# The expert loop of a routed mixture begins six turns early, over the end of the output projection

## The chip, the cores and the metric

The kernel runs on one core of a Trainium2 chip. The time is device microseconds of one execution; three runs of the kernel before gave 644.03, 645.91 and 646.73 us, median 645.91 us.

## The reference, cut to what matters

One encoder layer over 512 tokens of width 1024, in float32. Every token goes to two of sixteen experts.

```python
h = rmsnorm(x, norm_mix); proj = h @ w_in                 # retention and attention heads from proj
x = x + mix @ w_out                                       # the output projection
h = rmsnorm(x, norm_ffn)
# group = argmax(h @ w_rg) of 4; in it, top 2 of 4 experts by h @ w_re; weights by softmax
for each token, for its 2 experts e:
    hid = silu(h @ w_gate[e]) * (h @ w_up[e])             # 1024 -> 512
    moe += weight * (hid @ w_down[e])                     # 512 -> 1024
x = x + moe
x = x + sigmoid(rmsnorm(x, norm_ple) @ w_ple_gate) * (p @ w_ple_proj)
out = rmsnorm(x, norm_final)
```

## The kernel before, in words

All engines run programs written out by hand and meet at semaphores. The input projection, the heads and the output projection come first. The output projection (L1574 to L1589) has 16 steps m on TensorE: 24 products with weights split into a high and a low part (three_pass, L1371 to L1373), then the transposes of step m-1 (x1_transpose, L1542) and the router's logits of step m-2 (L1555). Each of the two waits for what another engine makes of the step before: the transposes for VectorE's sum x1_add, the logits for ScalarE's copy x1T_ready (wait L1552). Ahead of its products a step waits for a free bank (L1568).

Then the routing. VectorE (route) finds experts, slots and tables; TensorE helps it with two products of ranks and 16 of slot rows, turns p, and keeps itself busy between them with products of ones (kept_warm, L1580). GpSimd gathers the rows of the first two blocks (L677), once rows_ready is up. The last table, step_code (L1066), holds a code for each block of 64 slots: which pair of weight buffers it uses and how often they have been loaded.

The experts' work is 20 blocks for the inputs used. Gate and up weights lie in a ring of three buffers, down weights in one of four. A block of 64 slots is two groups of 32 that may belong to two neighbouring experts, so there are six variants of the gate/up product (three of 32 pairs of weight load and product, three of 64) and eight of the down (four of 16, four of 32). TensorE's loop (L1664) runs one turn per block; a turn reads a code from step_code (code_of, L1662), walks an If/Else chain (one_of, L1608) to the variant of gate_up, then does the same for down of the block before:

```python
with pe.If(number == pair):
    products((pair // 2, (pair + 1) // 2 % n))
if pair + 1 < 2 * n:
    with pe.Else():
        one_of(products, number, n, pair + 1)
```

The first two codes match no variant. Turn 0 therefore walks both chains to their ends, waits for table_ready and runs eight warming products (L1669 and after); turn 1 has the first gate/up product (L1634), turn 2 the second and the first down (L1654).

SP's queue asks for the weights: experts 0 and 1 during the output projection; expert 2's gate and up behind the rows of h and p; down 3 when the rows of h are stored (s_h2), down 2 when the tables and p's transposes are ready; then for each expert from 3 on (load_gu L590, load_dn L593) one half when gu_half_done says that the first half of the old buffer is used up, the other at gu_done, the next down at dn_done.

## Time and profile before

| what | value |
|---|---|
| median of three runs | 645.91 us |
| the profiled execution, its own time | 644.0 us |
| span of its trace, first to last instruction | 642.2 us |
| TensorE busy, mean granted clock | 578.1 us (90%), 0.964 |
| VectorE, ScalarE, GpSimd busy | 288.5, 186.8, 72.0 us |
| output projection, from its first transposes to its last | 231 to 280 us |
| routing, to the table step_code | 280 to 300 us |
| expert loop on TensorE, first to last product | 318 to 570 us |
| share of the chain that ended last | TensorE 70%, DMA 14%, VectorE 7%, "issue" 4% |

Times in the trace are from the span's first instruction. A wait called "issue" is one in which the engine waited for nothing that the profile shows. TensorE's queue (PEldq in the rows) is its sequencer: it reads registers, compares, branches and waits for semaphores, and hands weight loads and products to the array. Its own instructions are not counted as busy, but the source view of a line lists them with their durations in ns. q8 is a queue that moves instructions.

### The profile page before, as it was taken

The numbers are of one execution on the slowest core, as the hardware profiler recorded it, in microseconds if no ns is written. First come the engines' busy times: TensorE is split into PE (matmuls) and PEld (weight loads), VectorE is DVE, ScalarE is ACT, GpSimd is POOL, SyncE is SP. The second block draws the span as 40 slices with busy tenths as digits, with TensorE's granted clock in tenths as the row PEclk, the third lists the DMA queues.
The fourth block names the chain that finished last, engine by engine and source line by source line (L and its number), as shares of the span: only waits on it lengthen the run. The fifth ranks groups of instructions, "written<-read, shape, count | busy, mean of one in ns | idle before, by whom it ended". The sixth has DMA issues, their size and how long they took to land.

```text
span 642.2 us, 9631 instructions
## 1 busy us (share of the span) xinstructions
PE 578.1 (90%) x3460; PEld 379.6 (59%) x3461; DVE 288.5 (45%) x627; ACT 186.8 (29%) x414; POOL 72.0 (11%) x111
## 2 busy tenths in 40 slices
PE   9999999999999999995489999997997776888994
PEld 8988877878989999995223223232232221235883
DVE  4521365456254333275135454543532333565753
ACT  5622255546443543331000000000000000343774
POOL 0000000000000000002113223232232222210000
PEclk9999999999999999989599999998997889989998
DMA  9852213212120159569278999999999999715001
GB/s 309 216 213 86 79 54 131 66 63 70 67 66 31 36 217 423 214 222 420 100 278 338 421 417 421 419 420 421 421 420 420 422 421 412 278 65 231 33 34 65
DMA packets 45586, 151.52 MB, mean 236 GB/s; under 512 B 8296, under 2 KB 27632, under 8 KB 35056
## 3 DMA queue, kind: packets, MB, share of 16 engines
q1 hardware_dynamic: 41520, 139.77, 55.5%
q0 software_dynamic: 3744, 11.02, 4.4%
q8 instruction: 22, 0.36, 0.2%
q10 hardware_dynamic: 288, 0.27, 0.2%
q14 instruction: 12, 0.10, 0.0%
HBM read 141.61 MB, written 9.45 MB: 235 GB/s over the span
## 4 chain that ended last, share of the span: by engine, by line
PE 70%; DMA 14%; DVE 7%; issue 4%; ACT 2%; SPq 2%; DVEq 0%
PE bank L1634 15%; DMA ring_gu<-in_w_up 13%; PE bank L1371 13%; PE bank L1373 12%; PE bank L1372 12%; PE bank L1654 8%; PE bank L1453 2%; PE bank L1426 2%; DVE ple_lo L1302 2%; SPq L590 1%; PE bank L1467 1%; DMA gmix<-in_norm_mix 1%; PE bank L1555 1%; PE bank L1436 1%; PE bank L1591 1%
## 5 line engine op out<-in xcount | busy, mean ns | idle before, releaser
L1634 PE MATMUL bank<-ring_gu,rowsT 128*64 128x512 f32 (+1 forms) x800 | 151.1, 623 | 25.5 <-DMA ring_gu<-in_w_up 21.1
L1634 PEld LDWEIGHTS bank<-ring_gu,rowsT 128*64 128x64 f32 (+1 forms) x800 | 45.9, 132 | 128.8 <-issue 102.4
L885 ACT ACTIVATE silu_g<-bank 128x256 f32<-128x256 f32 x20 | 7.7, 385 | 247.1 <-PE bank L1634 247.1
L1654 PE MATMUL bank<-ring_dn,hidT 128*64 128x512 f32 (+1 forms) x400 | 74.2, 604 | 4.5 <-DVE hidT L1256 4.2
L1275 DVE STREAM_TRANSPOSE rowsT<-rows 128x512 f32<-128x512 f32 x21 | 23.4, 1113 | 115.4 <-PE bank L1634 109.5
L1084 DVE TENSOR_TENSOR w_lo<-w_raw,w_hi 128x2048 fp32r<-128x2048 f32 x17 | 39.0, 2292 | 76.8 <-ACT w_hi L751 65.0
L1256 DVE STREAM_TRANSPOSE hidT<-hid 32x128 f32<-32x128 f32 x160 | 64.2, 402 | 1.9
L1371 PE MATMUL bank<-w_hi,hT_hi 128*128 128x256 f32 x192 | 55.4, 289 | 0.8 <-issue 0.6
L1373 PE MATMUL bank<-w_hi,hT_lo 128*128 128x256 f32 x192 | 54.3, 283 | 0.0
L1372 PE MATMUL bank<-w_lo,hT_hi 128*128 128x256 f32 x192 | 54.3, 283 | 0.0
L1654 PEld LDWEIGHTS bank<-ring_dn,hidT 128*64 128x64 f32 (+1 forms) x400 | 22.3, 128 | 54.1 <-issue 54.1
L1371 PE MATMUL bank<-hT_hi,w_hi 128*128 128x512 f32 x128 | 50.9, 398 | 0.4 <-issue 0.4
L1372 PE MATMUL bank<-hT_lo,w_hi 128*128 128x512 f32 x128 | 49.9, 390 | 0.0
L1373 PE MATMUL bank<-hT_hi,w_lo 128*128 128x512 f32 x128 | 49.9, 390 | 0.0
L677 POOL DMA_INDIRECT rows<-h_rows,src_now x40 | 38.3, 957 | 21.9 <-POOL src_now L670 12.7
L1371 PEld LDWEIGHTS bank<-w_hi,hT_hi 128*128 128x128 f32 x192 | 36.7, 191 | 2.5 <-issue 2.4
L677 POOL DMA_INDIRECT rows<-h_rows,src_row x4 | 3.9, 969 | 294.4 <-DVE src_row L1044 293.5
L1372 PEld LDWEIGHTS bank<-w_lo,hT_hi 128*128 128x128 f32 x192 | 36.8, 192 | 0.0
L1373 PEld LDWEIGHTS bank<-w_hi,hT_lo 128*128 128x128 f32 x192 | 36.8, 191 | 0.0
L1267 DVE COPY y_blk<-bank 128x512 f32<-128x512 f32 x20 | 13.8, 692 | 46.0 <-PE bank L1654 43.8
L751 ACT ACTIVATE w_hi<-w_raw 128x2048 fp32r<-128x2048 f32 x17 | 32.4, 1906 | 0.1
L1371 PEld LDWEIGHTS bank<-hT_hi,w_hi 128*128 128x128 f32 x128 | 24.0, 188 | 8.5 <-issue 3.8
(218 smaller groups left out, 906.0 us busy)
## 6 DMA issues: line engine op xcount, KB each, us to landing
ring_gu<-in_w_gate SPq DMA_DIRECT2D x32, 1024.0 KB
ring_gu<-in_w_up SPq DMA_DIRECT2D x32, 1024.0 KB
ring_dn<-in_w_down SPq DMA_DIRECT2D x16, 2048.0 KB, 19.6
w_raw<-in_w_in SPq DMA_DIRECT2D x13, 1024.0 KB, 5.0
w_raw<-in_w_out SPq DMA_DIRECT2D x4, 1024.0 KB, 4.9
ple_gate_raw<-in_w_ple_gate SPq DMA_DIRECT2D x4, 1024.0 KB, 30.4
yg<-y_rows SPq DMA_DIRECT2D x8, 512.0 KB, 7.2
xr<-in_x SPq DMA_DIRECT2D x4, 512.0 KB, 8.8
```

What stands on the lines that cost most here:

```text
L677: pool.indirect_dma_start(out=rows[buf][:, g, :], out_offset=None, in_=h2_rows, in_offset=rows_of).then_inc(s_rows[buf], 16)
L751: nc.scalar.activation(w_hi[u % 2][:], w_raw[u % 2][:], ACT.Copy).then_inc(hi_done, 1)
L1084: V.tensor_tensor(w_lo[u % 2][:], w_raw[u % 2][:], w_hi[u % 2][:].bitcast(F32), ALU.subtract).then_inc(lo_done, 1)
L1256: last = V.transpose(hidT[(2 * q + h) * GRP:(2 * q + h + 1) * GRP, :, g * GRP:(g + 1) * GRP], hid[c * GRP:(c + 1) * GRP, h * P:(h + 1) * P ...
L1267: V.tensor_copy(y_blk[buf][:], b_dn[:]).then_inc(y_ready, 1)
L1275: V.transpose(rowsT[:].rearrange("p k (g s) -> p g k s", g=2), rows[buf][:].rearrange("p g (d k) -> p g k d", k=KD)).then_inc(xT_ready, 1)
L1302: V.scalar_tensor_tensor(ple_lo[q][:, k, :], ple_gate_raw[:, k, q * HALF:(q + 1) * HALF], gple[:, k:k + 1], ple_hi[q][:, k, :].bitcast(F32 ...
L1371: T.matmul(o, w_of(w[0], k), m_of(m[0], k), start=(k == 0), stop=False)
L1372: T.matmul(o, w_of(w[0], k), m_of(m[1], k), start=False, stop=False)
L1373: last = T.matmul(o, w_of(w[1], k), m_of(m[0], k), start=False, stop=(k == KD - 1))
L1634: last = T.matmul(b_gu[q * BLK + t:q * BLK + t + n, :], rowsT[:, k, t:t + n], ring_gu[s][:, :, k, q * UC:(q + 1) * UC], start=(k == 0), st ...
L1654: last = T.matmul(b_dn[q * BLK + t:q * BLK + t + n, :], hidT[:, kf, t:t + n], ring_dn[s][:, kf, q * (D // 2):(q + 1) * (D // 2)], start=(k ...
```

## The change

The loop on TensorE gets six turns ahead of the real ones. Early turns 0 to 4 run the last five steps of the output projection (out_step 11 to 15), early turn 5 runs everything between projection and loop (routed), the wait for the table and its warming products included. The first seven entries of step_code come from a constant table; code 15 (NONE) passes a chain by, and the codes 6, 7, 8 of gate/up and 8, 9 of down are markers: entries of the chains without a product, put behind the second, fourth and sixth gate/up variant and behind the fourth and eighth down variant. The number of turns is no register any more but is read in every turn (turn_limit), since the loop begins before it is known. On SP, down 2 and down 3 are asked for behind the landing of the first two blocks' rows; before, down 3 was asked ahead of it.

```diff
-CODE_DN, CODE_GU_LOADS, CODE_DN_LOADS = 8, 128, 1024
-NO_GU, NO_DN = 2 * N_GU, 2 * N_DN
+CODE_DN, CODE_GU_LOADS, CODE_DN_LOADS = 16, 256, 2048
+GU_ORDER = [0, 1, 6, 2, 3, 7, 4, 5, 8]
+DN_ORDER = [0, 1, 2, 3, 8, 4, 5, 6, 7, 9]
+NONE = 15
+EARLY = 6
+EARLY_CODES = [(NONE, NONE), (6, NONE), (7, NONE), (8, 8), (NONE, 9), (NONE, NONE), (NONE, NONE)]
+TURNS = 32
...
@@ SP @@
-            sp.wait_ge(s_h2, 16 * (NT + 1))
-            load_dn(3)
-
             sp.wait_ge(table_ready, 1)
             sp.wait_ge(p_T, D_PLE // P)
+            for buf in range(ROW_BUFS):
+                sp.wait_ge(s_rows[buf], 32)
             load_dn(2)
+            load_dn(3)
...
@@ VectorE, routing @@
+                V.tensor_scalar(turn_limit[:], steps_r[:, N_EXPERTS - 1:], EARLY + 1 - ROUND, None, ALU.add)
...
-                V.scalar_tensor_tensor(step_code[:, 2:2 + MAX_BLOCKS], turns[1][:], float(CODE_DN_LOADS - 2 * N_DN * CODE_DN), code[1][:],
+                V.scalar_tensor_tensor(step_code[:, EARLY + 1:EARLY + 1 + MAX_BLOCKS], turns[1][:], float(CODE_DN_LOADS - 2 * N_DN * CODE_DN), code[1][:],
...
@@ VectorE, ahead of the first scores @@
+            dve.wait_ge(s_const, 16)
+            V.tensor_copy(step_code[:, 0:EARLY + 1], early_codes[0:1, 0:EARLY + 1]).then_inc(early_ready, 1)
+            V.tensor_copy(turn_limit[:], early_codes[0:1, EARLY + 1:EARLY + 2]).then_inc(early_ready, 1)
...
@@ TensorE @@
-            for m in range(NT * OUT_UNITS):
+            def out_step(m):
...
-            x1_transpose(NT * OUT_UNITS - 1)
-            logits(NT * OUT_UNITS - 2)
-            logits(NT * OUT_UNITS - 1)
+            for m in range(NT * OUT_UNITS - (EARLY - 1)):
+                out_step(m)
...
+            def routed():
+                x1_transpose(NT * OUT_UNITS - 1)
+                logits(NT * OUT_UNITS - 2)
+                logits(NT * OUT_UNITS - 1)
...
+                pe.wait_ge(rows_ready, 1)
+                pe.wait_ge(table_ready, 1)
+                kept_warm(8)
+
+            def early_turn(turn, t=0):
+
+                with pe.If(turn == t):
+                    if t < EARLY - 1:
+                        out_step(NT * OUT_UNITS - (EARLY - 1) + t)
+                    else:
+                        routed()
+                if t < EARLY - 1:
                     with pe.Else():
-                        one_of(products, number, n, pair + 1)
+                        early_turn(turn, t + 1)
+
+            def one_of(products, number, order, n):
+
+                with pe.If(number == order[0]):
+                    if order[0] < 2 * n:
+                        products((order[0] // 2, (order[0] + 1) // 2 % n))
+                if len(order) > 1:
+                    with pe.Else():
+                        one_of(products, number, order[1:], n)
...
-                one_of(products, code % CODE_DN, N_GU)
+                number = code % CODE_DN
+                with pe.If(number < NONE):
+                    one_of(products, number, GU_ORDER, N_GU)
...
-                one_of(products, code // CODE_DN % (CODE_GU_LOADS // CODE_DN), N_DN)
+                number = code // CODE_DN % (CODE_GU_LOADS // CODE_DN)
+                with pe.If(number < NONE):
+                    one_of(products, number, DN_ORDER, N_DN)
...
-            with pe.Fori(0, MAX_BLOCKS + 2) as turn:
-                with pe.If(turn < total + 2):
-                    with pe.If(turn < total + 1):
-                        gate_up(turn, code_of(turn + 1))
-                    down(turn, code_of(turn))
-                    with pe.If(turn < 1):
-                        pe.wait_ge(table_ready, 1)
-                        kept_warm(8)
+            pe.wait_ge(early_ready, 2)
+            with pe.Fori(0, EARLY + MAX_BLOCKS + 1) as turn:
+                limit = pe.value_load(turn_limit[0:1, 0:1], min_val=EARLY + 1, max_val=EARLY + 1 + MAX_BLOCKS)
+                with pe.If(turn < limit):
+
+                    step = (turn + (TURNS + 1 - EARLY)) % TURNS
+                    with pe.If(turn + 1 < limit):
+                        gate_up(step, code_of(turn + 1))
+                    down(step, code_of(turn))
+                    with pe.If(turn < EARLY):
+                        early_turn(turn)
```

What stands in lines "..." of routed is what stood between the last logits and the loop before, unchanged.

TensorE's order, first where the loop begins. Before, the slot rows' products, p's transposes and eight warming products stand ahead of it (ISA rows are register operations):

```order
L1591 MATMUL bank<-blk_rows,slot_oh 128x56 x16
L1599 MATMUL bank<-small,p_sb 128x128 x8
L1580 MATMUL bank<-ones 128x128 x8
L1604 TENSOR_LOAD cum_i
L1604 ISA x2
L1664 UNCONDITIONAL_BRANCH
L1664 ISA
L1665 COMPARE_AND_BRANCH
L1666 REGISTER_ALU
L1666 COMPARE_AND_BRANCH
L1662 ISA
L1662 TENSOR_LOAD step_code
```
Now it begins behind the logits of step 10 (the file is longer ahead of it, so L1634 before is L1664 now, L1608 is L1637, L1662 is L1696, L1580 is L1592):

```order
L1555 MATMUL bank<-small,xr 128x128 x2
L1568 MATMUL bank<-w_r,x1T_162 128x20 x2
L1699 UNCONDITIONAL_BRANCH
L1700 TENSOR_LOAD turn_limit
L1700 ISA x2
L1701 COMPARE_AND_BRANCH
L1704 REGISTER_ALU
L1704 COMPARE_AND_BRANCH
L1696 ISA
L1696 TENSOR_LOAD step_code
L1696 ISA x2
L1672 REGISTER_ALU
```
Behind the branch there is one more read in each turn (turn_limit). The slot rows' products have moved to the end of the loop's body, into the last arm of a chain of turns (L1626) that begins behind the down's chain:

```order
L1637 UNCONDITIONAL_BRANCH
L1707 COMPARE_AND_BRANCH
L1626 COMPARE_AND_BRANCH
L1384 MATMUL bank<-w_hi_51,mix_d_62 128x256
L1385 MATMUL bank<-w_lo_53,mix_d_62 128x256
L1386 MATMUL bank<-w_hi_51,mix_d_63 128x256
```
The steps of the output projection that stood in a row now stand in arms of that chain, each behind the walks of a turn.

SP's order, between the rows of h and the loop's first requests, with the waits. Before:

```order
L608 DMA h_rows<-h_55 128x1024 [waits h2_ready] x4
L611 DMA p_sb<-in_p 128x4x256
L590 DMA ring_gu_156<-in_w_gate 128x2048
L590 DMA ring_gu_156<-in_w_up 128x2048
L590 DMA ring_gu_156<-in_w_gate 128x2048
L590 DMA ring_gu_156<-in_w_up 128x2048
L593 DMA ring_dn_160<-in_w_down 128x4096 [waits h2_stored]
L593 DMA ring_dn_159<-in_w_down 128x4096 [waits p_transposed,block_tables_ready]
L597 TENSOR_LOAD cum_i
L597 ISA x2
```
Now:

```order
L618 DMA h_rows<-h_55 128x1024 [waits h2_ready] x4
L621 DMA p_sb<-in_p 128x4x256
L600 DMA ring_gu_157<-in_w_gate 128x2048
L600 DMA ring_gu_157<-in_w_up 128x2048
L600 DMA ring_gu_157<-in_w_gate 128x2048
L600 DMA ring_gu_157<-in_w_up 128x2048
L603 DMA ring_dn_160<-in_w_down 128x4096 [waits block_rows_loaded0,block_rows_loaded1,p_transposed,block_tables_ready]
L603 DMA ring_dn_161<-in_w_down 128x4096
L607 TENSOR_LOAD cum_i
L607 ISA x2
```
Down 3 (the last of the four ring buffers) has moved behind down 2, and the first of them waits for the rows of both buffers too.

## Rows read from the trace of the kernel before

**Rows 1.** The page: the span; DMA busy tenths in 40 slices.
```profile
span 642.2 us, 9631 instructions
DMA  9852213212120159569278999999999999715001
```
**Rows 2.** The chain that ended last, 299 to 330 us: start, us, what.
```profile
299.81 0.18 DVE step_code L1066
300.00 14.19 issue
314.19 3.77 PE bank L1580 x16
317.96 7.93 PE bank L1634 x32
```
**Rows 3.** Source view of L1608, TensorE's queue, three stretches: count, min/median/max ns, starts.
```profile
L1608 PEldq COMPARE_BRANCH  x5: 215/251/5217, 299.0 to 300.3; - x5
L1608 PEldq COMPARE_BRANCH  x2: 226/1624/3022, 306.8 to 307.1; - x2
L1608 PEldq COMPARE_BRANCH  x3: 207/213/2455, 311.0 to 313.8; - x3
```
**Rows 4.** DMA view, instruction queue: packets, MB, share; 225-282, 0-316, 0-585 us.
```profile
q8 instruction: 4, 0.07, 0.5%
q8 instruction: 20, 0.33, 0.5%
q8 instruction: 20, 0.33, 0.2%
```
**Rows 5.** Source view, control of the loop in TensorE's queue: single turns, and L1604.
```profile
L1662 PEldq FUSED_REGOPS  x2: 52/107/162, 357.0 to 357.5; - x2
L1608 PEldq ALU_OP  x1: 46/46/46, 357.8 to 357.8; - x1
L1608 PEldq COMPARE_BRANCH  x1: 169/169/169, 367.5 to 367.5; - x1
L1608 PEldq COMPARE_BRANCH  x9: 68/200/219, 373.4 to 376.4; - x9
L1608 PEldq FUSED_REGOPS  x1: 116/116/116, 374.4 to 374.4; - x1
L1604 PEldq TENSOR_LOAD <-cum_i x1: 495/495/495, 296.5 to 296.5; - x1
```
**Rows 6.** Output projection: two pitches (chain), a wait of TensorE's queue, the last transposes (timeline).
```profile
258.25 0.36 PE bank L1555 x4
261.79 0.36 PE bank L1555 x4
L1568 PEldq EVENT_SEMAPHORE  x1: 51/51/51, 260.0 to 260.0; - x1
279.81 0.44 PE L1542 MATMUL bank<-small,xr 128*128 128x128 f32 x2
```
**Rows 7.** The timeline of TensorE inside the loop: start, us, work [idle before].
```profile
366.64 3.64 PE L1654 MATMUL bank<-ring_dn,hidT 128*32 128x512 f32 x32 [0.31 <-issue]
370.76 7.09 PE L1634 MATMUL bank<-ring_gu,rowsT 128*64 128x512 f32 x32 [0.48 <-issue]
438.23 5.34 PE L1634 MATMUL bank<-ring_gu,rowsT 128*32 128x512 f32 x32 [3.08 <-DMA ring_gu<-in_w_up]
```
**Rows 8.** By stretch: length, five engines busy, clock, DMA share, GB/s.
```profile
260.00:265.00 5.00, 5.00 (x45) 5.00 (x44) 0.42 (x1) 0.78 (x3) 0.00 (x0) 1.00 0.91 381
340.00:400.00 60.00, 58.41 (x396) 17.80 (x394) 28.92 (x62) 2.06 (x6) 19.74 (x29) 1.00 1.00 414
```
**Rows 9.** Timeline of VectorE and of SP's queue: first rows turned, first requests of the loop.
```profile
305.85 1.09 DVE L1275 STREAM_TRANSPOSE rowsT<-rows 128x512 f32<-128x512 f32 x1 [5.86 <-DMA rows<-h_rows,src_row]
322.47 0.33 SPq L590 DMA_DIRECT2D ring_gu<-in_w_gate  x1
338.47 0.33 SPq L593 DMA_DIRECT2D ring_dn<-in_w_down  x1
```

More of the change, by code:

```diff
@@ L260, in trunk @@
         (ident, tri, iota4, first_slots, grp_marks, ring_marks, minus_slot, pair_rows,
-         row_offset) = [small[:, a:a + w] for a, w in zip(starts, widths)]
+         row_offset, early_codes) = [small[:, a:a + w] for a, w in zip(starts, widths)]
         subln_b = at("subln_b", 98.25, [P, P])
@@ L1580, in kept_warm @@
                     T.matmul(b_proj[2][:, 0:P], ones[:], ones[:], start=True, stop=True)
-            pe.wait_ge(x1_add, NT * OUT_UNITS)
-            kept_warm(14)
-            pe.wait_ge(member_ready, 1)
-            T.matmul(b_rank[:, 0:80], ones[:], prefix[:].rearrange("p i e -> p (i e)"), start=True, stop=False)
-            T.matmul(b_rank[:, 0:64], tri, member[:, 1:].rearrange("p i e -> p (i e)"), start=False, stop=True).then_inc(rank_done, 1)
-            kept_warm(14)
-            for w in range(2):
-                pe.wait_ge(slot_oh_ready, 1 + w)
-                for n in range(2 * NT):
-                    last = T.matmul(b_rows[w],
-                                    slot_oh[:, n, :], blk_rows[:, w, n, :],
-                                    start=(n == 0), stop=(n == 2 * NT - 1))
-                last.then_inc(rows_done, 1)
@@ L1596, in _ @@
-            pe.wait_ge(s_pple, 16)
-            for c in range(D_PLE // P):
-                for t in range(NT):
-                    last = T.transpose(b_score[c][:, t * P:(t + 1) * P], p_sb[:, t, c * P:(c + 1) * P], ident)
-                last.then_inc(p_T, 1)
-            kept_warm(8)
-            pe.wait_ge(rows_ready, 1)
-            total = pe.value_load(cum_i[0:1, N_EXPERTS - 1:N_EXPERTS], min_val=N_EXPERTS // 2, max_val=MAX_BLOCKS)
-            def one_of(products, number, n, pair=0):
-                with pe.If(number == pair):
-                    products((pair // 2, (pair + 1) // 2 % n))
-                if pair + 1 < 2 * n:
-                    with pe.Else():
-                        one_of(products, number, n, pair + 1)
+            def routed():
+                x1_transpose(NT * OUT_UNITS - 1)
+                logits(NT * OUT_UNITS - 2)
+                logits(NT * OUT_UNITS - 1)
+                pe.wait_ge(x1_add, NT * OUT_UNITS)
+                kept_warm(14)
+                pe.wait_ge(member_ready, 1)
+                T.matmul(b_rank[:, 0:80], ones[:], prefix[:].rearrange("p i e -> p (i e)"), start=True, stop=False)
+                T.matmul(b_rank[:, 0:64], tri, member[:, 1:].rearrange("p i e -> p (i e)"), start=False, stop=True).then_inc(rank_done, 1)
+                kept_warm(14)
+                for w in range(2):
+                    pe.wait_ge(slot_oh_ready, 1 + w)
+                    for n in range(2 * NT):
+                        last = T.matmul(b_rows[w],
+                                        slot_oh[:, n, :], blk_rows[:, w, n, :],
+                                        start=(n == 0), stop=(n == 2 * NT - 1))
+                    last.then_inc(rows_done, 1)
+                pe.wait_ge(s_pple, 16)
+                for c in range(D_PLE // P):
+                    for t in range(NT):
+                        last = T.transpose(b_score[c][:, t * P:(t + 1) * P], p_sb[:, t, c * P:(c + 1) * P], ident)
+                    last.then_inc(p_T, 1)
+                kept_warm(8)
+                pe.wait_ge(rows_ready, 1)
+                pe.wait_ge(table_ready, 1)
+                kept_warm(8)
@@ L1618, in column_tiles, with gate_up @@
                 return [(q, g * GRP, GRP, slots[g]) for g in range(2) for q in range(2)]
-            def gate_up(turn, code):
+            def gate_up(step, code):
                 loads = code // CODE_GU_LOADS % (CODE_DN_LOADS // CODE_GU_LOADS)
                 def products(slots):
-                    pe.wait_ge(xT_ready, turn)
-                    pe.wait_ge(hid_ready, turn)
+                    pe.wait_ge(xT_ready, step)
+                    pe.wait_ge(hid_ready, step)
                     for k in range(KD):
@@ L1639, in products, with down @@
                     last.then_inc(gu_done, 1)
-                one_of(products, code % CODE_DN, N_GU)
-            def down(turn, code):
+                number = code % CODE_DN
+                with pe.If(number < NONE):
+                    one_of(products, number, GU_ORDER, N_GU)
+            def down(step, code):
                 loads = code // CODE_DN_LOADS
                 def products(slots):
-                    pe.wait_ge(hidT_ready, turn)
-                    pe.wait_ge(y_ready, turn)
+                    pe.wait_ge(hidT_ready, step)
+                    pe.wait_ge(y_ready, step)
                     pe.wait_ge(s_dn[slots[0]], 16 * loads + 16)
```

12 lines of the change are left out of this document (7 added, 5 removed).

## Prediction

> **What bounds the kernel now.** I read the page first: DMA is fully busy over the expert loop from about 340 us on, with a hole ahead of it [rows 1]. The chain that ended last puts a name to that hole: behind the block table (step_code, written by VectorE at 300.0) come 14.19 us of "issue", in which TensorE waits for nothing that the profile names, then the eight warming products, and the first gate/up product begins at 317.9 [rows 2]. The source view of L1608, the If/Else chain of product variants, tells what its queue did: in turn 0, whose code matches no variant, most comparisons take 0.2 us, but three take 5.22, 3.02 and 2.46 us, 10.7 in all [rows 3]. The instruction queue q8 moved 16 KB fetches in that time, about one per 250 instructions (four over the sixteen output steps from 225 to 282, at 62 instructions a step), twenty up to 316 us and still twenty up to 585, behind the loop [rows 4]. So the first walk brings the loop's code in, and after it the code stays.
>
> The rest of the turn is work of the queue itself. From one turn I read: reading and decoding a code takes 0.8 us (first operation at 357.0, next one at 357.8); seven skipped variants between 374.5 and 376.4 make 0.27 us each; the way from the end of a down (367.5) to the next gate/up takes 3.2 us with two skips, of which the short mixed down covered all but 0.48 us [rows 5, 7]. The queue issues quickly: 32 pairs of the mixed down, which began at 366.6, were all issued by 367.5 [rows 5, 7]. In the loop this hides behind products. In the output projection a step lasts 3.54 us and there the queue is free again 1.4 us into it: step 10's products begin at 258.6, behind the transposes of 258.25, and by 260.0 all of them are issued, since the first wait of step 11 (L1568) passes then [rows 6]. So **some 2 us per step is the cover for anything that is added to the queue there.**
>
> **The change, part by part.** *Taken away:* after the table there remain the eight warming products' issue (0.5 us), a loop branch, the read of the limit, the read of a code, comparisons and waits: 3.8 us. The first gate/up then starts 3.8 us after the table instead of 17.9, so 14.1 us are won. That product itself took 7.93 us against 7.09 for a later one [rows 2, 7], since TensorE had just stood still; with the gap gone I take 0.9 more. **Gain 15.0.**
>
> *Added, the early turns.* Each of the six reads three values: two codes at 0.8 us, and the limit, which has no index, at 0.7 (the like read of L1604 takes 0.495 us before its decoding [rows 5]); the loop branch, comparisons and arithmetic add about 1.5, and matches 0.36. To that come the taken branches at 0.27 us, counted from the two orders and from the table of early codes: turn 0 skips 2 gate/up variants, leaves that chain and skips the down chain (4 in all); turn 1 has 8, turn 2 has 12, turn 3 has 9, turn 4 has 15 (nine skipped entries of the down chain and four of the chain of turns among them), turn 5 has 7. That gives 5.2, 6.3, 7.4, 6.6, 8.2 and 5.9 us ahead of the step that each turn ends in. Issuing a step takes some 1.2 us (between the 1.0 us of the mixed down and the 1.4 above). Since 1.2 + 6.3 is more than 3.54, the queue sets the pace from here: step 11 starts at 260.1 + 5.2 = 265.3, step 12 at 272.8, step 13 at 281.4, step 14 at 289.2, step 15 at 298.6, and the last transposes at 305.7 where before they stood at 279.81 [rows 6]. **Cost 25.9.** Everything of the routing hangs on them, so none of it is hidden.
>
> *Moved: the fetches.* The loop now also holds five steps (310 instructions) and the routing (some 290); by 250 a fetch it is about seven fetches long. Its early turns jump far ahead: in turn 0 to the down chain, to the chain of turns, and to the loop's end. I take three fetches on demand, as before, one of them while DMA is 0.91 busy with the first experts' weights [rows 8]: 3.5 + 3.0 + 3.0. The ends are nothing (if the next piece always comes in time) and 5.2 us each, 15.7. **Cost 9.5.** I take the middle because the blocks between are brought by being next in line, as three of the first walk's jumps show that did not stall.
>
> *The loop's real turns* get the read of the limit and two comparisons, 1.2 us, and up to 0.5 for skipped markers. Under a plain down, 3.6 us of products, there was 0.7 us to spare, so 0.5 to 1 us shows per turn. From 340 to 400 us DMA is at 1.00 while TensorE is busy 58.4 of 60 us, and from 438 it waits for weights [rows 8, 7]; there the delay costs nothing. It shows in the first three and the last three turns: **cost 3.**
>
> *Downs 2 and 3 behind the first rows.* The first rows landed at 305.8, at the end of those 4 MB [rows 9], 5.9 us after VectorE began to wait. Asked behind them, I let the rows land within 3 us of the gathers, before the first gate/up at 303.8 of the old clock; if they did not move, 3.2 us would be lost. The two downs then take 10 us (4 MB at 414 GB/s [rows 8]) out of what was a hole. The first request of the loop came 4.6 us after the first product's start and the next down 20.6 after it [rows 2, 9]; 10 us of downs and 10 us of expert 3's gate/up fit between, so the stream of weights keeps its distance to TensorE. Nothing for or against.
>
> The eight columns of the constant table, two copies on VectorE in the projection and one more small operation in the routing (0.18 us, as step_code's [rows 2], ahead of its wait for the row sums) are hidden.
>
> Sum: 25.9 + 9.5 + 3.0 - 15.0 = **+23.4 us**. The profiled execution took 644.0 us (span 642.2) and would take 667.4; the median, 645.9, stands 1.9 above it, so I predict **669 us**.
>
> **What the skill says.** The trace first: the loop of some four fetches ran from 316 to the end with no fetch at all [rows 4]. The Trainium skill ("Runtime: NRT & Kernel Launch", Instruction fetch mechanics) gives TensorE 128 KiB in 16 KiB blocks, and says too that there are only two lines, so that a taken branch outside them always fetches. By the two lines the old loop would have fetched in every turn, so the trace contradicts them; the 128 KiB it does not contradict. By that size, an estimate from the page: eight blocks, and the new loop's seven plus the one behind it would fill them exactly.
>
> **Rivals.** *A. Fetches on every turn (0.08).* If seven blocks and the one that follows don't fit, the loop's first block goes each time its last is entered, and each real turn stalls 2.5 to 3.0 us. The down covers none of it any more, so a turn goes from the 10.7 us of a gate/up and a down [rows 7] to about 13.9; its 20 turns make +64, or +35 where DMA's 12.2 us per block (16 experts of 6.3 MB over 20 blocks at 414 GB/s) hides part: 700 to 735 us. For it speaks only the size; before, five blocks stayed.
>
> *B. The walk is hidden (0.09).* If the queue runs so far ahead of the array that the early turns' 5 to 8 us hide behind queued products, only the gain and the loop's cost are left: 645.9 - 15.0 + 3 = **634 us, faster**. The point is a cover of 5 us per step. Against it stand the 2 us of [rows 6] and the 0.48 us gap that 3.2 us already left behind a down [rows 7].
>
> *C. The walk shows, the fetches don't (0.17):* 669 - 9.5 = 660 us.
>
> *D. The visits don't bring the code.* If a jump over a piece brings only where it lands, pieces never touched in the early turns are fetched in the first real ones, at 3 us each. That moves three stalls and adds perhaps three: up to 678, inside my range.
>
> **The numbers.** The forecast with its spread (655 to 682) has 0.60, C 0.17, A 0.08, B 0.09, a cancelling of both halves 0.04 (a quarter of it faster), slower still by other ways 0.02. The range 648 to 692 leaves out A, B and part of the last two. About 0.5% is what a measurement of this kernel tells from no change. Faster 0.10, same 0.03, slower 0.87.
>
> **What would show it.** The 15.5 us of "issue" ahead of the warming products gone, and the first gate/up product within 4 us of the table. The last five output steps 7 to 9 us apart instead of 3.54, with idle time "issue" before each; a granted clock at its lower level there would not matter. Comparisons of 2.5 to 5 us in turn 0 and nowhere later, and q8 with no fetch inside the real turns. It is wrong if the steps stay under 5 us apart, if long comparisons come back in real turns, or if TensorE waits for weights of experts 2 and 3.

## The result, and the profile after

| | before | changed |
|---|---|---|
| median | 645.81 us (4 runs, 644.03 to 646.73) | 682.07 us (4 runs, 680.16 to 682.75) |
| ratio | | 1.056, 95% interval 1.0529 to 1.0591 |
| span of the profiled execution | 642.2 us | 680.4 us |
| TensorE busy, mean granted clock | 578.1 us, 0.964 | 589.4 us, 0.946 |

The change makes the kernel slower by 36.3 us. The direction was right and the time lies in the range of 648 to 692; the forecast, +23.4 us or 669 us, was too small.

The page of the changed kernel: span, TensorE's busy tenths, its clock and DMA in 40 slices of 17 us.

```profile
span 680.4 us, 9987 instructions
PE   9999999999999994456879988999989777878995
PEclk9999999999999998676798998999999988969998
DMA  9841311132101396011769999999999999715001
```

Slices 16 to 19 (255 to 323 us) are new: TensorE is busy for about half of the time, at a lower clock, and from the second of them on DMA, which has brought the first experts' weights, moves next to nothing.

The chain through that stretch (start, us, what):

```profile
262.15 12.52 issue
274.67 0.55 PE bank L1384
280.54 6.63 issue
287.17 0.55 PE bank L1384
293.58 3.44 issue
297.02 0.55 PE bank L1384
302.07 4.26 issue
311.51 4.94 issue
316.45 0.55 PE bank L1384
323.19 1.80 issue
324.98 0.66 PE bank L1555 x2
```

Before, every step took 3.54 us, and the last transposes stood at 279.81 [rows 6]. Now steps 11 to 15 begin at 274.67, 287.17, 297.02, 306.32 and 316.45, each behind idle time that the profile calls issue, and the last transposes stand at 324.98, 45.2 us later.

TensorE's queue in the same stretch, source view (count, min/median/max ns, starts): the chain of variants, the comparison that jumps over the down's chain, the arms of early turns, all in turns 0 and 1; and the chain of variants again in all real turns.

```profile
L1637 PEldq COMPARE_BRANCH  x4: 68/226/5811, 262.6 to 263.3; - x4
L1692 PEldq COMPARE_BRANCH  x2: 226/2159/4092, 270.1 to 286.1; - x2
L1626 PEldq COMPARE_BRANCH  x2: 71/1741/3411, 274.4 to 277.4; - x2
L1637 PEldq COMPARE_BRANCH  x227: 63/200/218, 347.5 to 598.0; - x114
```

The first three rows hold the three long comparisons of the first walk, 5.81, 4.09 and 3.41 us, as [rows 3] has them for the kernel before. The fourth: no comparison of the real turns took more than 218 ns. The instruction queue agrees, with 20 fetches up to 283 us and still 20 up to 620:

```profile
q8 instruction: 20, 0.33, 0.5%
q8 instruction: 20, 0.33, 0.2%
```

The timeline from the table to the first gate/up product:

```profile
344.60 0.17 DVE L1076 SCALAR_TENSOR_TENSOR step_code<-turns,code 1x25 int32<-1x25 f32 x1
346.40 1.10 DVE L1288 STREAM_TRANSPOSE rowsT<-rows 128x512 f32<-128x512 f32 x1 [1.63 <-issue]
348.09 2.37 PE L1664 MATMUL bank<-ring_gu,rowsT 128*64 128x512 f32 x10 [1.15 <-DVE rowsT L1288]
```

The table stands at 344.77 and the first gate/up at 348.09, 3.3 us later, where before it was 17.9 [rows 2]. The first rows are turned 1.6 us behind the table, where before it was 5.85 [rows 9]. So what the change is for, it does.

TensorE's waits inside the loop, changed kernel and then the kernel before (us in total, times, longest):

```profile
PE bank L1384 <- issue: 32.7, 7, 12.5
PE bank L1664 <- issue: 13.8, 11, 2.5
PE bank L1664 <- DMA ring_gu<-in_w_up: 12.5, 6, 3.8
```

```profile
PE bank L1634 <- DMA ring_gu<-in_w_up: 21.1, 10, 4.1
PE bank L1634 <- issue: 2.4, 4, 0.8
```

From the first gate/up on the distance to the kernel before grows: 30.2 us at the first (348.09 against 317.89 in the timeline), 42.8 at the eleventh (467.44 against 424.67). Most of that is the issue time ahead of gate/up products, 13.8 us instead of 2.4 (the first row, 32.7 us, is that of the output projection's products). Then TensorE comes into the part where it waits for weights, those waits are 12.5 us instead of 21.1, and the distance falls to 32.8 us at the seventeenth and 33.5 at the last down.

Behind the loop 4.7 us more are lost. The last down and the first product behind the loop, changed and before:

```profile
597.88 6.62 PE L1686 MATMUL bank<-ring_dn,hidT 128*64 128x512 f32 x16 [4.22 <-DVE hidT L1269]
606.49 15.67 PE L1720 MATMUL bank<-ple_proj,pT 128*128 128x512 f32 x32 [1.99 <-issue]
```

```profile
564.38 5.35 PE L1654 MATMUL bank<-ring_dn,hidT 128*64 128x512 f32 x16 [4.20 <-DVE hidT L1256]
569.66 14.00 PE L1681 MATMUL bank<-ple_proj,pT 128*128 128x512 f32 x32
```

And the source view of what the queue does between them, a read of the limit in the changed kernel, a comparison in the one before:

```profile
L1700 PEldq TENSOR_LOAD <-turn_limit x5: 305/306/321, 598.9 to 604.6; - x5
```

```profile
L1665 PEldq COMPARE_BRANCH  x5: 214/214/214, 565.4 to 568.4; - x5
```

In both kernels the loop goes on for five turns that hold no block. Before they took 0.74 us each (comparisons at 565.4 to 568.4) and were over under the last down. Now each also reads the limit and takes 1.4 us (reads from 598.9 to 604.6); with the read of total behind the loop the queue comes out at 606.4, 2.0 us behind the last down, and the 32 products behind it run partly at a lower clock (15.67 us instead of 14.00, granted clock 0.89 instead of 1.00). A further 1.3 us lie in the last down itself (6.62 us instead of 5.35, granted clock 0.55 instead of 0.68). It stands behind the same 4.2 us of waiting for hidT in both kernels, and the reads, which come while it runs, don't explain it; why the clock rose later there is open.

The account of the profiled executions, 680.4 against 642.2:

| part | forecast | measured |
|---|---|---|
| to the last transposes | 25.9 + 9.5 | +45.2 |
| last transposes to the start of the first gate/up | -14.1 | -15.0 |
| from there to the start of the last down | +3.0 - 0.9 | +3.3 |
| from there to the end | 0 | +4.7 |
| sum | +23.4 | +38.2 |

(The profiled executions are 38.2 us apart, the medians 36.3.)

### The profile page after: what moved, and what is told of

Its sections match the earlier page's. It is cut to its first block, busy times and chain, and to the rows that moved or that the text cites. A ratio compares the mean times of both kernels' runs of the same rounds, so it can differ in the third digit from the quotient of the medians.

```text
span 680.4 us, 9987 instructions
## 1 busy us (share of the span) xinstructions
PE 589.4 (87%) x3460; PEld 393.9 (58%) x3461; DVE 289.0 (42%) x629; ACT 187.0 (27%) x414; POOL 71.9 (11%) x111
## 4 chain that ended last, share of the span: by engine, by line
PE 79%; issue 9%; DMA 5%; DVE 4%; ACT 2%; SPq 1%; DVEq 0%; POOL 0%; ACTq 0%; POOLq 0%
PE bank L1664 19%; PE bank L1384 13%; PE bank L1385 12%; PE bank L1386 12%; PE bank L1686 10%; DMA ring_gu<-in_w_up 5%; PE bank L1720 2%; PE bank L1466 2%; PE bank L1439 2%; PE bank L1392 1%; SPq L600 1%; PE bank L1480 1%; PE bank L1568 1%; PE bank L1592 1%; PE bank L1449 1%
## 5 line engine op out<-in xcount | busy, mean ns | idle before, releaser
L1664 PE MATMUL bank<-ring_gu,rowsT 128*64 128x512 f32 (+1 forms) x800 | 148.9, 617 | 29.5 <-issue 13.8
L1664 PEld LDWEIGHTS bank<-ring_gu,rowsT 128*64 128x64 f32 (+1 forms) x800 | 49.4, 130 | 128.0 <-issue 109.3
L1288 DVE STREAM_TRANSPOSE rowsT<-rows 128x512 f32<-128x512 f32 x21 | 23.4, 1113 | 102.0 <-PE bank L1664 100.4
L1384 PE MATMUL bank<-w_hi,mix_d 128*128 128x256 f32 x64 | 21.9, 343 | 31.8 <-issue 31.8
L1280 DVE COPY y_blk<-bank 128x512 f32<-128x512 f32 x20 | 13.8, 692 | 49.1 <-PE bank L1686 49.1
L1237 DVE TENSOR_TENSOR xr<-bank,xr 128x256 f32<-128x256 f32 x16 | 6.7, 423 | 65.6 <-PE bank L1386 65.6
```

Of the source, the lines that this page charges most:

```text
L1280: V.tensor_copy(y_blk[buf][:], b_dn[:]).then_inc(y_ready, 1)
L1288: V.transpose(rowsT[:].rearrange("p k (g s) -> p g k s", g=2), rows[buf][:].rearrange("p g (d k) -> p g k d", k=KD)).then_inc(xT_ready, 1)
L1384: T.matmul(o, w_of(w[0], k), m_of(m[0], k), start=(k == 0), stop=False)
L1664: last = T.matmul(b_gu[q * BLK + t:q * BLK + t + n, :], rowsT[:, k, t:t + n], ring_gu[s][:, :, k, q * UC:(q + 1) * UC], start=(k == 0), st ...
```

## The experiments

Twelve experiments ran, e6 on the same kernel as e3. The diffs are against the kernel before or the changed kernel, as said. Ratios are to runs of the kernel before on the same chip, whose median was 645.3 to 645.9.

### e1: turn 0 taken out of the kernel before

```diff
+            pe.wait_ge(table_ready, 1)
+            kept_warm(8)
-            with pe.Fori(0, MAX_BLOCKS + 2) as turn:
+            with pe.Fori(1, MAX_BLOCKS + 2) as turn:
...
-                    with pe.If(turn < 1):
-                        pe.wait_ge(table_ready, 1)
-                        kept_warm(8)
```

> The kernel before with its turn 0 taken out: table_ready and the eight warming products stand ahead of the loop, which begins at turn 1, whose first gate/up product lies right behind the loop's header. Theory (the 14.2 us behind the table are a first walk through code that was not there, and it can lie under products): the first gate/up starts about 3.5 us behind the table or when the first rows are turned, whichever is later, so at about 307 instead of 317.9; the long comparisons (two or three, 8 to 11 us together) come behind gate/up 0 and mostly under its 7 us; the second gate/up near 318 to 321 instead of 327.9. Total 635 to 639. Rival (the fetches have to be paid on TensorE wherever they stand): second gate/up at 326 or later and 643 to 646. Rival (the stream of weights sets the end): first gate/up early, but TensorE waits longer for ring_gu from 420 us on, 642 to 646.

Measured: 647.8 us, ratio 1.0034 (1.0008 to 1.0060). TensorE's timeline and the chain of variants between the first two gate/ups:

```profile
306.01 8.78 PE L1634 MATMUL bank<-ring_gu,rowsT 128*64 128x512 f32 x32 [3.85 <-DVE rowsT L1275]
328.78 9.44 PE L1634 MATMUL bank<-ring_gu,rowsT 128*64 128x512 f32 x32 [13.98 <-issue]
L1608 PEldq COMPARE_BRANCH  x12: 68/218/4863, 310.4 to 328.3; - x12
```

The first gate/up came at 306.0 as expected. The three long comparisons, 3.5, 4.3 and 4.9 us, with the walk of the down's chain took the queue from 310.1 to 328.3, and of that only 4.7 us were covered by queued products. The second gate/up came at 328.8, 0.9 us later than before. So the first rival describes what happened, though the time lies even above its 643 to 646: **a first walk of 18 us isn't hidden by a group of products of 8.8 us, of which 4.7 are left when the queue is free.**

### e2: SP's order alone

```diff
-            sp.wait_ge(s_h2, 16 * (NT + 1))
-            load_dn(3)
-
             sp.wait_ge(table_ready, 1)
             sp.wait_ge(p_T, D_PLE // P)
+            for buf in range(ROW_BUFS):
+                sp.wait_ge(s_rows[buf], 32)
             load_dn(2)
+            load_dn(3)
```

> The kernel before with the order of downs 2 and 3 of the change alone (both behind the landing of the first two blocks' rows). Theory: the first rows land within 2 us of the last gather (about 302 instead of 305.8), nothing uses it since the first gate/up starts at 317.9 anyway; no wait for a down; 645 to 647. Rival (down 3 comes too late or pushes expert 3's gate/up back): waits for ring_dn or ring_gu appear ahead of 400 us and it is 1 to 4 us slower.

Measured: 644.3 us, ratio 1.0001 (0.9969 to 1.0033): the same. The first rows were turned at

```profile
302.10 1.09 DVE L1275 STREAM_TRANSPOSE rowsT<-rows 128x512 f32<-128x512 f32 x1 [1.63 <-issue]
```

instead of 305.85 [rows 9], with no wait for a down, and nothing used it. As the theory had it, this part of the change is worth nothing by itself.

### e3 and e6: no marker visited

The changed kernel with one line different, run twice:

```diff
-EARLY_CODES = [(NONE, NONE), (6, NONE), (7, NONE), (8, 8), (NONE, 9), (NONE, NONE), (NONE, NONE)]
+EARLY_CODES = [(NONE, NONE)] * (EARLY + 1)
```

> The changed kernel with all seven early codes NONE: no marker is visited, both chains are passed by in every early turn. Theory (turn 0 has brought all of the loop's code, the visits bring nothing): turns 1 to 4 lose 28 skipped comparisons, 7.7 us in all, the same seven instruction fetches in turn 0 and none later; 673 to 676. Rival (the visits bring the pieces in): comparisons of 2.5 to 5 us appear in the first real turns and the gain is given back, 679 to 684. By the clock theory the issue of a step, 2.8 us at half clock in the changed kernel, gets nearer 1.5 where the granted clock stays up, which would take off up to 4 us more.

> The kernel with all early codes NONE once more, for a second profile. In the first profile (684.3 us, two of five executions took that long, three 673 to 675) turn 1 fetched the code of turn 0 a second time: long comparisons of 5.5, 3.9 and 3.7 us. Theory (that second round is the whole difference): a profile of about 674 us has the three long comparisons in turn 0 alone, with some eight fetches less, and one of about 685 has both rounds. Rival (the second round is always there and the difference lies elsewhere): both rounds and 674 us.

Measured: three of e3's five executions took 673.1 to 674.5 us, ratio 1.0432 (1.0388 to 1.0476), and e6's single one 676.2 us. The median of these four, 674.0, is 8.0 us under the changed kernel, and the 28 comparisons were put at 7.7. The other two executions of e3 took 684 and 686 us, and e3's profile is of one of these: its trace shows the fetches of turn 0 a second time in turn 1. The instruction queue up to 620 us in the profile of e6 (676.2 us) and of e3 (684.3 us):

```profile
q8 instruction: 20, 0.33, 0.3%
```

```profile
q8 instruction: 26, 0.43, 0.3%
```

Six fetches more, and a second set of long comparisons (5.5, 3.9 and 3.7 us). So in the traced short execution turn 0 brings all that the loop needs (seven fetches behind three long jumps) with no visit; that the other short ones are alike is taken from their times. In the traced long one, code of turn 0 is fetched again in turn 1. Whether visits prevent that stays open: the changed kernel's four executions lay within 2.6 us, too few to tell it from chance. Why the second round comes at all no run here shows.

### e4: two early turns instead of six

The changed kernel with EARLY = 2 and all codes NONE (and the constant table four columns narrower).

> As the one before (codes NONE), but two early turns instead of six: the loop begins behind step 14 of the output projection, turn 0 runs step 15, turn 1 the routing. Theory: each of the four turns taken out cost about 4.3 us (4.4 to 5.2 us of walk and 2.8 us of issue against a pitch of 3.54), so 17 us less than the one with six: 656 to 660, the fetches of turn 0 (12 to 13 us over the usual) unchanged. Rival (the cost sits in the fetches and the first turn, later turns hide their walk under products): under 6 us less.

Measured: 655.3 us, ratio 1.0142 (1.0100 to 1.0184), 18.3 us less than the short executions of e3 (673.6). One more execution of e4 took 671.9 us; it has no trace, so whether it fetched twice isn't known. The fetches did not stay unchanged. e4's profile has two long comparisons:

```profile
L1672 PEldq COMPARE_BRANCH  x2: 238/2234/4229, 277.5 to 293.0; - x2
L1692 PEldq COMPARE_BRANCH  x2: 232/2151/4070, 282.7 to 294.2; - x2
```

e6's has three, 6.8, 4.1 and 3.7 us, so 6.4 us of the difference are stalls of fetches. The first gate/up stood at 318.37 in e4 and at 342.45 in e6, 24.1 us apart; without those 6.4 that is 4.4 us per turn, and by the medians it is 3.0, where 4.3 was worked out. So most of the cost is per early turn, but not all that e4 saved.

### e7: a read in every turn of the kernel before

```diff
-                with pe.If(turn < total + 2):
-                    with pe.If(turn < total + 1):
+                now = pe.value_load(cum_i[0:1, N_EXPERTS - 1:N_EXPERTS], min_val=N_EXPERTS // 2, max_val=MAX_BLOCKS)
+                with pe.If(turn < now + 2):
+                    with pe.If(turn < now + 1):
```

> The kernel before with the number of blocks read again in every turn (0.77 us per turn of TensorE's queue), nothing else. Theory (this read is most of what the changed loop costs, 1.0 us per turn where the down is plain, given back where weights are waited for): gaps called issue ahead of gate/up products grow by 0.7 us, TensorE is 8 to 10 us behind at the 14th gate/up, waits for ring_gu shrink by most of it, and 647.5 to 650 remains. Rival (fully hidden): 645 to 646.5. Rival (nothing is given back): 655 or more.

Measured: 652.6 us, ratio 1.0112 (1.0076 to 1.0149), 6.7 us slower than before and more than I had expected. In the loop the way was that of the theory, the size was not: TensorE was 4.8 us behind at the eleventh gate/up (429.5 against 424.7), 0.9 at the fourteenth, where I had put 8 to 10, and 0.7 at the last down, since the waits for weights give it back. But behind the loop:

```profile
565.11 5.98 PE L1654 MATMUL bank<-ring_dn,hidT 128*64 128x512 f32 x16 [4.21 <-DVE hidT L1256]
573.66 15.46 PE L1682 MATMUL bank<-ple_proj,pT 128*128 128x512 f32 x32 [2.57 <-issue]
```

the five empty turns stick out 2.6 us beyond the last down, and the products behind them take 15.5 us instead of 14.0. These are 4.0 us, against 0.7 in the loop: **here one read per turn costs more in the five turns without a block than in the twenty with one.** It shows by itself the term that my sum lacked.

### e8: the changed kernel with SP's old order

The diff of e2, reversed, on the changed kernel.

> The changed kernel with SP's old order (down 3 when the rows of h are stored, down 2 at the tables, neither behind the rows). Theory: down 3 is long there by then, down 2 shares the DMA engines with the first rows, which land 1 to 3 us later than at 346.2 of the changed kernel and now hold up the first gate/up, since the gap that hid them is gone: 682.5 to 685. Rival (no effect): within 1 us of 682.

Measured: 684.5 us against 682.1, ratio 1.0599 (1.0562 to 1.0636) against 1.0560 (1.0529 to 1.0591), which overlap. The profile doesn't bear out my reason. The rows were turned 1.6 us behind the table (at 349.49, table written at 347.85), exactly as with the new order; the whole execution was 2.9 us later from 54 us on, long before SP's order matters, and its span is 2.2 us longer. Down 3 was asked for at 331.0 and down 2 at 347.87, behind the last gather of the first rows (347.22), so neither held them up. The theory fell though the time lies in its 682.5 to 685; the trace shows no effect of the order. Whether the other three executions were late for the same reason isn't known.

### e11: shorter steps

The changed kernel; steps 11 to 15 of the output projection have only the first of their three passes (the low parts are left out).

```diff
+                if m >= NT * OUT_UNITS - (EARLY - 1):
+                    for q in chunks:
+                        last = T.matmul(b_proj[(P1_OUTS + m) % PROJ_BANKS][:, 0:UC], mix_of(0, q)[:, i * P:(i + 1) * P],
+                                        w_hi[u % 2][:, MIX_ROWS[q], :], start=(q == 0), stop=(q == KD - 1))
+                    return last
```

> The changed kernel with the output projection's last five steps cut to the first of their three passes (8 products instead of 24, the low parts left out): 30 instructions a step instead of 62. Theory (TensorE's queue holds some 36 instructions, so that a step of 62 is issued only when 13 of its 24 products have run, 2.8 us at half clock where I had put 1.2; 30 fit in at once): from the first wait of a step (L1581) to the next turn's header 0.5 to 0.8 us instead of 2.8, the last transposes at 313 to 315 instead of 325.0, the total 669 to 673. Rival (a step costs the time its products run, 5.1 us at half clock, before the queue goes on): 3.4 us less per step, 665 or under. Rival (the walk alone sets the pitch): no change over 3 us.

The first wait of steps 12 to 15 and the first operation of the next turn, in e11 and in the changed kernel (steps 11 to 15 there, L1581 and L1699):

```profile
L1586 PEldq EVENT_SEMAPHORE  x4: 51/51/51, 283.6 to 305.8; - x4
L1704 PEldq ALU_OP  x4: 39/39/39, 284.2 to 306.2; - x4
```

```profile
L1581 PEldq EVENT_SEMAPHORE  x5: 51/51/51, 274.6 to 316.3; - x5
L1699 PEldq ALU_OP  x5: 39/39/39, 280.9 to 319.4; - x5
```

The last pair of the first fence is 305.8 and 306.2, 0.5 us; that of the second is 316.3 and 319.4, 3.1 us, both with the 0.2 us of leaving the arm. The last transposes stood at 311.85 instead of 324.98, 13.1 us earlier and more than the 10 to 12 expected. The first theory held, and it gives an estimate from these rows: when the last of a step's 62 instructions is handed over, 2.8 us behind the first, 13 pairs of weight load and product have started at 0.21 us each, and 62 less 26 leaves 36; 30 are taken at once. **The queue holds some 36 instructions, and a step of 62 blocks it until the array has worked off the rest, at whatever clock the array has.** The total, 676.0 us, fell by 6.0 only and can't be compared: the router now sees other values, and the blocks that it makes need not be the same.

### e5, e9, e10: the fetches in the routing's slack

The kernel before with SP's new order, and:

```diff
+            def routed():
+                ...
+                pe.reg_load(blocks, cum_i[0:1, N_EXPERTS - 1:N_EXPERTS])
+                pe.wait_ge(table_ready, 1)
+                kept_warm(8)
...
+            blocks = pe.alloc_register("blocks")
+            pe.reg_mov(blocks, MAX_BLOCKS)
             with pe.Fori(0, MAX_BLOCKS + 2) as turn:
+                now = pe.snap(blocks, min_val=N_EXPERTS // 2, max_val=MAX_BLOCKS)
+                with pe.If(turn < now + 2):
+                    with pe.If(turn > 0):
+                        with pe.If(turn < now + 1):
+                            gate_up(turn, code_of(turn + 1))
+                    with pe.If(turn > 1):
+                        down(turn, code_of(turn))
+                    with pe.If(turn < 1):
+                        routed()
```

e9 moves the first kept_warm(14) of routed ahead of the loop; e10 also puts sp.wait_ge(rank_done, 1) ahead of load_gu(2, 0).

> The kernel before with one early turn made cheap: the loop begins behind the last logits of the output projection, turn 0 passes both chains by with one comparison each (no code is read, no variant compared) and runs the routing, the table wait and the warming products; the number of blocks is a register loaded in that arm; turn 1 skips the down; downs 2 and 3 behind the rows. Theory (the fetches can be paid in the slack ahead of member_ready, 5.5 us from 281.6 to 287.1 in the profile before, and the code then stays): two or three fetch stalls of 3 to 4 us and 1 us of header move the table from 300.0 to 302 to 304; the first gate/up follows it by 3 to 4 us, at 305 to 308, and the second by 10 more, at 315 to 318 instead of 327.9; two cheap comparisons more per turn; total 634 to 639. Rival (code passed by is not brought, only where a jump lands and the block behind): the stalls come back in turns 1 and 2, second gate/up at 322 or later, 642 to 648. Rival (stream of weights sets the end): first gate/up early, longer waits for ring_gu, 643 or more.

> The kernel with the routing in turn 0 of the loop (642.6 us, e5), with the 14 warming products moved from the arm to ahead of the loop, so that they run under the fetch stalls. In e5 they ran at half clock behind the stalls, 5.4 us, and held up the rank products (298.3, although member_ready was up at 287). Theory: rank products right behind the walk, at 293 instead of 298.3; the first gate/up at 308.5 to 309.5 instead of 314.0; 636 to 638.5. Rival (the end is set by the stream of weights, which begins when expert 3 is asked for): as much earlier at first, but longer waits for ring_gu, 640 to 642.

> As the one before, and the four requests of expert 2's gate and up (4 MB) wait for rank_done, so that they don't stand in the DMA queues when the loop's code is fetched. In e5 the second stall lasted 7.5 us: the fetch began 4.7 us into it, while those 4 MB moved; with idle queues a stall took 2.0 to 3.6. Theory (instruction fetches queue behind weights): second stall 3 to 4 us, rank products near 289, first gate/up at 304.5 to 306, 632 to 635. Rival (the length of a stall has nothing to do with the other transfers): it stays above 6 us and the time equals the one before or is worse by up to 3 us, since expert 2 comes later.

Measured: e5 642.6 us, ratio 0.9964 (0.9942 to 0.9986); e9 640.6 us, 0.9924 (0.9898 to 0.9949); e10 638.9 us, 0.9915 (0.9889 to 0.9940). All three beat the kernel before, by less than I had expected. The first gate/up came at 314.0 (e5), 315.9 (e9, whose profiled execution was 2.9 us later than e5's from 65 us on) and 311.2 us (e10), each behind its forecast, since a stall was longer than 3 to 4 us; of the 4.5 to 5.5 us that I had forecast for e9 over e5, 1.0 is there when that lateness is taken off. The jump over the down's chain in e9 and in e10, with the stretch 291 to 296 (last: clock, DMA share, GB/s):

```profile
L1676 PEldq COMPARE_BRANCH  x22: 75/80/7307, 291.6 to 557.1; - x22
291.00:296.00 5.00, 0.00 (x0) 0.00 (x0) 0.00 (x0) 0.00 (x0) 0.00 (x0) 0.50 1.04 421
```

```profile
L1677 PEldq COMPARE_BRANCH  x22: 75/80/4688, 289.3 to 552.2; - x22
291.00:296.00 5.00, 1.82 (x8) 1.83 (x9) 0.57 (x4) 0.00 (x0) 0.00 (x0) 0.50 0.01 3
```

With expert 2's 4 MB in the queues (share 1.04) that jump took 7.3 us, with them held back (0.01) 4.7. In e5, with those 4 MB moving, it had been 7.5. q8 moved nothing in the first 3.1 us of e9's stall and two fetches behind them, in e10 nothing in the first 0.6. The warming products moved ahead cost something too, since the queue has to take them first: the first jump began at 286.4 (e9) and 284.4 (e10) instead of 281.7, of which 2.9 and 0.3 us are the whole execution's own lateness. So by one trace of each, a fetch waits for weights that move, but more than half of a stall is there with idle DMA too, as the 4.1 and 3.4 us of the changed kernel's turn 0 say. The times don't tell e9 from e10, since their intervals nearly coincide.

### e12: the short walk

```diff
                 last.then_inc(p_T, 1)
-            kept_warm(8)
...
                 with pe.If(turn < total + 2):
-                    with pe.If(turn < total + 1):
-                        gate_up(turn, code_of(turn + 1))
-                    down(turn, code_of(turn))
+                    with pe.If(turn > 0):
+                        with pe.If(turn < total + 1):
+                            gate_up(turn, code_of(turn + 1))
+                    with pe.If(turn > 1):
+                        down(turn, code_of(turn))
```

with SP's new order.

> The kernel before, with the loop where it was: turn 0 passes both chains by with one comparison each instead of reading two codes and comparing them with all 14 variants, turn 1 skips the down, the eight warming products behind p's transposes are left out, and downs 2 and 3 stand behind the first rows. The 14 warming products ahead of the rank products stay. Theory (the fetches overlap the last 5 us of the table's making and the queue has nothing else to do there): the walk starts at 295.5 instead of 297.4, two stalls of 3 to 3.5 us, ahead of the requests for downs 2 and 3, end it at 302 to 304; the first gate/up at 305.5 to 308 instead of 317.9, the second at 315 to 318; 633 to 638, better than the 638.9 of e10. Rival (blocks of code that are jumped over are fetched later): stalls of 3 to 5 us in turns 1 and 2, second gate/up at 320 to 325, 639 to 644. Rival (stalls are 5 us here, since the gathers and expert 2 move): first gate/up at 310 to 312, 638 to 641.

Measured: **635.6 us, ratio 0.9852 (0.9827 to 0.9877)**, the fastest of all: 10.2 us under the kernel before and 46 under the changed one. The chain from the table to the first gate/up, and the two jumps (source view):

```profile
301.88 0.18 DVE step_code L1066
302.07 4.30 issue
306.37 3.77 PE bank L1580 x16
310.14 7.67 PE bank L1633 x32
L1665 PEldq COMPARE_BRANCH  x22: 67/68/3945, 296.9 to 550.4; - x22
L1668 PEldq COMPARE_BRANCH  x22: 68/79/5237, 300.9 to 550.9; - x22
```

The first walk is two jumps of 3.9 and 5.2 us from 296.9 on, instead of two reads and sixteen comparisons, three of them long. The gap behind the table is 4.3 us instead of 14.2, and the first gate/up starts at 310.1 instead of 317.9. None of the 42 later comparisons of these two lines took over 1 us. The second gate/up came at 319.8, at the edge of the rival of later fetches (320 to 325), but behind a wait for VectorE's hid and not for code; the stalls were those of the second rival, and the time lies in the range of the theory. In the profile all of the gain is there at the first gate/up (7.8 us) and is kept to the last down (8.2). Three things changed here: the new order of SP is worth nothing by e2, and without the eight products the queue reads the number of blocks at 295.73 instead of 296.51, so they can account for 0.8 us of the earlier walk at most. What is left: the warming products run at the lower clock, 3.77 us, and the gate/up, which the queue had ready at 308.7, starts behind them. Leaving them out wasn't tried.

## Why the prediction was right in direction and too small

**The gap behind the table** was read rightly: "14.1 us are won" became 14.6 and the first gate/up "3.8 us after the table" became 3.3; the other 0.4 of the 15.0 us up to it lie in the routing. The 0.9 us for the first product were no gain: the profile gives them at the first (7.09 us) and takes them back at the second (8.78), which stands in the account's third row.

**The walks** were sized well: 39.6 us for six turns, 38.5 measured. That skipped variants, reads and taken branches are paid one by one in the output projection was the reason for "slower", and e3 and e4 bear it out.

**Issuing a step failed**, the term "Issuing a step takes some 1.2 us". It was 2.83 us in four steps and 2.33 in one, 7.7 us more in all. My rows for it were of an array at its full clock: at 0.12 us a product the queue is free behind some 12 of 24 products, in 1.4 us. Behind an idle stretch the granted clock was 0.54 (275 to 280 us), near the lower of its two levels, 1.2 of 2.4 GHz; a product took 0.21 us, and some 13 of them 2.8. The sentence that "a granted clock at its lower level there would not matter" was the error; e11 shows it from the other side. With 1.1 us less in the walks and 3.2 us more in the fetches this makes 9.8 us, which is what the +45.2 of the account have over the 35.4 forecast.

**The fetches:** 13.3 us in three long comparisons, 12.7 above their usual length, for a forecast of 9.5 and an upper end of 15.7. I had let DMA's load decide their length; two of the three came while it was nearly idle (share 0.02).

**The loop's real turns:** +3.3 for +2.1 (3.0 less the 0.9 above). The mechanism is the one given, a delay that shows until TensorE waits for weights; but the sum hides its size. TensorE fell 12.6 us further behind up to the eleventh gate/up and got 9.3 back, which I had not worked out, so that the small difference is in part luck. **The empty turns** are missing from my sum: I counted "the loop's real turns" for 20 blocks, and not the five behind them that hold none, in both kernels, and that took 0.74 us each and now take 1.4. They account for some 3.7 of the last 4.7 us, as e7 shows.

**Downs 2 and 3:** nothing for or against, as forecast (e2; e8's trace agrees).

So the direction rests on the walks, whose working held. That the time stayed in the range is in part luck: 682.1 lies at the upper end of my own spread (655 to 682), and the room above it was there for longer or repeated fetches, while most of what filled it were the issue of the steps and the empty turns, for which I had left none. Of the signs, the gap, the first gate/up and q8 came as named; the five steps stood 8.5 to 12.5 us apart instead of 7 to 9, and one comparison was longer than the 5 us named.

The rivals: A would have shown long comparisons in real turns; there is none. B needed a cover of 5 us per step; the idle times are 3.4 to 12.5. C needed the fetches gone. D isn't seen in the changed kernel; in e3 some executions repeat the fetches in turn 1. The 128 KiB in blocks of 16 KiB of the Trainium skill ("Runtime: NRT & Kernel Launch", Instruction fetch mechanics) agree with this loop, whose seven fetches were enough from 282 us to its end; its two lines are contradicted once more. The second round of e3 follows from neither.

## What to carry to other kernels

Code that runs for the first time behind jumps cost 2 to 7.5 us per long jump on the engine's queue here; look for it as "issue" with long comparisons, and make the first pass short before making it early. Work put in a loop turn is cheap only where queued work outlasts it: count the turn's queue time against what is queued, at the clock that idle time leaves, and count the loop's empty turns too. A register read per turn that the real turns nearly hide can show in full in the empty turns behind them.

## What was not expected of the hardware

With all codes NONE the same program on the same data took 673 to 676 us in four of six executions and 684 to 686 in two, and the two profiles, one of either kind, differ by a second round of fetches: the time then has two values that no source line explains. And a fetch takes long with idle DMA: 3.4 and 4.1 us of stall at a DMA share of 0.02, of which the fetch's transfer itself took 1.0 to 1.7 us.
